# Second block: output scales as rows through a DRAM scratch, and last units worked tile by tile

## The chip, the cores and the metric

One NeuronCore of a Trainium2 chip runs the whole kernel as one program. The metric is device time in microseconds (us); the kernel before takes 2780.32 us (median of three runs, 2779.09 to 2784.46). All arithmetic is float32; a product of matrices is made of three passes of TensorE (PE) over operands split into a rounded upper part (`_hi`) and a rest (`_lo`).

## What is computed

Two transformer blocks of two layers each, over 256 tokens of width 1024. The first block has two attention branches and a dense or an expert feed-forward net; the change leaves its arithmetic alone. In the second block each layer works on the 256 tokens `x` and, in its first layer only, on 256 context tokens `xc` as well. What the change touches is how the outputs are scaled and added (the same again for `xc`, with its own `cga1` and `cga2`):

```
mod = silu(c) @ w_mod[l] + b_mod[l]                 # 6 x 1024 numbers; another set for xc
sh1, sc1, ga1, sh2, sc2, ga2 = split(mod, 6)
...
o = merge_branches(y_ml, y_ga, y_na, zg, w_branch[l], w_out[l])
x = x + ga1 * rms_norm(o, g_post_mix[l])
f = conv_ffn(modulate(rms_norm(x, g_pre_ffn[l]), sh2, sc2), w_up[l], conv_w[l], conv_b[l], w_down[l])
x = x + ga2 * rms_norm(f, g_post_ffn[l])
```

So each output has, per side (tokens, context), one scale of 1024 numbers, `ga * g_post`. It varies along the row of a token, and every one of the 128 partitions that hold tokens needs all 1024 of them.

## The kernel before

**Layout.** Tokens lie on partitions: two tiles of 128 tokens for `x` (tiles 0 and 1), two for the context (tiles 2 and 3, first layer of the second block only). A `Segment` is a product of an activation with a weight matrix. The weights come in units of 512 KB through SyncE's (SP's) DMA queue, four in flight; ScalarE (ACT) writes the rounded part of a unit (`split`, L1060), VectorE (DVE) the rest (L1579), and PE then uses the unit, three passes per tile and chunk. Every engine walks the same `plan` of steps in order, with the work of a segment's last units two units (`AHEAD`) late; semaphores tie the engines. GpSimd (POOL) walks the same plan for the few things it does: it scales a part of the normalised rows (`scale`, L989) and loads the position biases (L1020).

**The four places of the change.** The second block has `mixed_out` (the product with `w_out`, a "post" segment) and `ffn` (the convolved net) in each of its two layers. Called A to D here: A is `mixed_out` of the first layer (four tiles, units of 24 matmuls), B the end of its `ffn` (four tiles), C is `mixed_out` of the second layer (two tiles, units of 12 matmuls) and D the end of its `ffn`, which is the end of the program. In A and C the output has two halves of 512 columns (q = 0 and 1), four units each; in B and D the down product has two halves of six units, the last unit of each with one chunk instead of two.

**The scales.** `mod_cols` (L2250) works out `mod_post`, the scales with the 1024 features on partitions (128 x 8, per side, per output). They are needed as rows. So `gain_diag` (L1649) has DVE multiply the identity by each column of eight (8 instructions per side), `gain_rows` (L2712) has PE multiply a matrix of ones by each of these diagonals, which leaves the row in all partitions of a PSUM bank, and ACT copies it to SBUF in A and C (L1340; in B one bank of four, L1158). In A and C this rides on the third unit; in B and D it is in the `tail`: diagonals at the fourth down unit, rows after the ninth.

**The ends.** An output is finished as follows: ACT squares it with a running sum (`square_outputs`, L1099) and takes the root, DVE multiplies it by the scale (the weighing: L1777, L1746, L1714), inverts the root (`update`, L1667) and adds the product to `x_tm`; then `turn` normalises the new `x_tm` (ACT squares it, `token_root`, L1455; DVE inverts and scales, `root`, L2270; PE transposes, L2656) and the next segment begins. In B and D the last unit is done for all tiles before the pair of tiles 0 and 1 is added (`add_pair`, L1700), weighed as a pair and then updated tile by tile (`finish_outputs`, L1694). In C the pair is squared and weighed once the last unit is done and updated at the head of `turn` (L2306). The dense net of the first block already ends tile by tile (`use_by_tiles`, L2445, with `add_first_tile`, L1582).

Of the kernel before, what the change touches and what calls it, by code (L numbers as in the profile page):

```python
# [13 lines left out]
P = 128  # L14
D = 1024
# [197 lines left out]
def build(nc, a, out):  # L213
    ctx = ExitStack()
    with ctx:
# [76 lines left out]
        ML_LO, ML_K = 32, 32 + ML_H  # L292
        ml_both = rounded("ml_both", Y_AT, 2, 2 * T)
# [43 lines left out]
        gain_diag_ready = sem("gain_diag_ready")  # L337
        gains_made = sem("gains_made")
        gains_saved = sem("gains_saved")
# [58 lines left out]
                 "o_squared": 0, "o_halfway": 0, "o_added": 0, "og": 0, "o_inverse": 0, "gains": 0, "gains_saved": 0, "mods": 0,  # L398
# [220 lines left out]
        def gains(which, diag, sides, dst=None):  # L619

            step = Step("gains", dict(count), which=which, diag=diag, sides=sides, dst=dst)
            took(gains=1, gains_saved=0 if dst is None else 1)
            return step
# [102 lines left out]
        def second_layer(l, before, ctx_turned):  # L726
# [129 lines left out]
            took(o_squared=nq, o_halfway=nq, og=2 * nq)  # L856
# [13 lines left out]
            seg.gains = gains(1, diag, nq // TT)  # L870
# [3 lines left out]
            took(o_squared=nq, og=nq, o_added=nq // TT, o_inverse=0 if nq == TT else 1, gains_saved=0 if nq == TT else 1)  # L874
# [22 lines left out]

        last_gain = view(FREE + 4096, NT)
# [72 lines left out]
        def _(pool):  # L971
# [55 lines left out]
        def _(act):  # L1027
# [71 lines left out]
            def square_outputs(seg, q, i, tiles, crossed=False):  # L1099

                n = seg.gains.at["o_squared"] + q * (seg.tiles // 2) + i
# [16 lines left out]
                ins.then_inc(o_squared, 1)  # L1118

# [25 lines left out]
            def tail(seg, it, j):  # L1145
# [3 lines left out]
                if j == seg.down_at + 9:  # L1149
                    act.wait_ge(seg.sig.results_saved, seg.result(it, FB) + 1)  # L1150
                    if seg.gains is None:
                        square_first(seg)
                    else:
                        for i in range(seg.tiles // 2):
                            square_outputs(seg, 0, i, [seg.o[:, 2 * i + t, 0:NT] for t in range(2)])
                        if seg.tiles > TT:
                            act.wait_ge(gains_made, seg.gains.at["gains"] + 1)
                            nc.scalar.activation(last_gain, ps[:, 7, :], ACT.Copy).then_inc(gains_saved, 1)  # L1158

            def save_half(seg, j, i):  # L1160
# [3 lines left out]
                if seg.evac in ("residual", "branch"):  # L1164
                    return
# [146 lines left out]
            def step(st, k):  # L1312
# [137 lines left out]
            def square_rest(seg, i):  # L1450

                act.wait_ge(o_added, seg.gains.at["o_added"] + i + 1)
# [47 lines left out]
            def turn(st):  # L1500
# [5 lines left out]
                if outputs:  # L1506
                    square_rest(st.seg, 0)
# [28 lines left out]
            for st in plan:  # L1536
# [10 lines left out]
                elif st.kind == "post":  # L1547
                    square_rest(st.seg, 0)
# [7 lines left out]
        def _(dve):  # L1556
# [31 lines left out]
            def save(seg, it, j):  # L1588
# [20 lines left out]
                elif q >= FB:  # L1609
                    if seg.tile is None or q == FB or it < seg.iters - 1:  # L1610
# [5 lines left out]
                    if seg.tile is not None and q > FB and it == seg.iters - 1:  # L1616
# [32 lines left out]
            def gain_diag(st, sides):  # L1649

                for s in range(sides):
                    for c in range(DC):
                        ins = nc.vector.tensor_scalar(st.diag[:, s, c, :], ident[:, :], mod_post[:, st.which, c, s:s + 1], None,
                                                      ALU.mult)
                ins.then_inc(gain_diag_ready, 1)

            def gain_row(seg, i, q):

                if seg.gains.dst is None and i and q:
                    return last_gain.unsqueeze(1).to_broadcast([P, 2, NT])  # L1660
                if seg.gains.dst is None:
                    return ps[:, 4 + 2 * i + q:5 + 2 * i + q, :].to_broadcast([P, 2, NT])
                return seg.gains.dst[:, i, q * NT:(q + 1) * NT]

            def update(seg, t, rest):

                root = rms[:, O_ROOT + t:O_ROOT + t + 1]  # L1667
                dve.wait_ge(o_squared, seg.gains.at["o_squared"] + seg.tiles // 2 + t // 2 + 1)
                if rest is not None:
                    dve.wait_ge(og_done, seg.gains.at["og"] + seg.tiles // 2 + t // 2 + 1)  # L1670
# [14 lines left out]
            def outer_inverse(seg):  # L1685

                dve.wait_ge(o_squared, seg.gains.at["o_squared"] + seg.tiles)
                if not seg.paced:
                    dve.wait_ge(og_done, seg.gains.at["og"] + seg.tiles)
# [3 lines left out]
            def finish_outputs(seg, it):  # L1693

                add_pair(seg, 0)
                weigh_pair(seg, 0)
                for t in range(TT):
                    update(seg, t, rest_of(seg))

            def add_pair(seg, i):  # L1700

                b = 4 * ((FB + 1) % 2)
                o = seg.o[:, 2 * i:2 * i + 2, NT:D]
                nc.vector.tensor_tensor(o, ps[:, b + 2 * i:b + 2 * i + 2, :], o, ALU.add).then_inc(o_added, 1)
                dve.wait_ge(o_added, seg.gains.at["o_added"] + i + 1)
# [3 lines left out]
            def weigh_pair(seg, i):  # L1709

                if i:
# [1260 lines left out]
```

## Time and profile before

| | us |
|---|---|
| median of three runs | 2780.32 |
| the profiled execution | 2781.0 |
| its span between first and last instruction | 2779.2 |
| PE busy | 2644.3 (95%) |
| DVE busy | 1677.7 (60%) |
| ACT busy | 1384.8 (50%) |
| POOL busy | 94.8 (3%) |
| DMA, mean over the span | 160 GB/s |

A timeline line gives the start and the length of an instruction (or of a run of equal ones, with their count), its engine, its line in the kernel, its output and inputs, and in brackets how long the engine sat idle before it and what released it. The ends of matmuls are modelled, so the time that a run of matmuls takes from the others is read from start to start.

### The profile page before, as it was taken

What the parts mean: (1) busy time and instruction counts of PE and PEld (TensorE: products, weight loads), DVE (VectorE), ACT (ScalarE), POOL (GpSimd) and SP (SyncE); (2) the same over time, 40 slices, a digit from 0 to 9 for tenths busy, and PEclk for the clock granted to TensorE, in tenths of its full rate; (3) what the DMA queues carried; (4) which work ended last, traced back from release to release, by engine and by line L of the source; (5) the groups of instructions that cost most, each with busy time, mean ns of one, the idle gap of its engine ahead of it and who ended that gap; (6) DMA issues with size and microseconds to landing.
All of it is one profiled execution on the core that took longest, in us unless ns stands there. A gap on an engine that the chain in (4) does not pass through costs nothing.

```text
span 2779.2 us, 40667 instructions
## 1 busy us (share of the span) xinstructions
PE 2644.3 (95%) x14804; PEld 2147.7 (77%) x14804; DVE 1677.7 (60%) x2560; ACT 1384.8 (50%) x2245; POOL 94.8 (3%) x104
## 2 busy tenths in 40 slices
PE   8999999998999999899999998999999899999998
PEld 7768888676888888688876777777777678667997
DVE  5754445756999998354645545553454456456766
ACT  5644335654777776434345344432333544455654
POOL 2000001000000000000000100000000110010000
PEclk9999999999999999899999999999999899999999
DMA  7439795435999997322321213544552234334464
GB/s 227 135 121 275 244 304 161 132 117 176 322 333 322 320 327 267 95 69 69 87 83 58 74 56 99 151 145 136 152 157 79 82 108 121 94 104 129 144 184 142
DMA packets 352458, 444.87 MB, mean 160 GB/s; under 512 B 19616, under 2 KB 197920, under 8 KB 352288
## 3 DMA queue, kind: packets, MB, share of 16 engines
q1 hardware_dynamic: 349792, 435.44, 49.6%
q0 software_dynamic: 2208, 6.79, 0.8%
q8 instruction: 108, 1.77, 0.3%
q14 instruction: 62, 0.51, 0.1%
q10 hardware_dynamic: 288, 0.36, 0.0%
HBM read 441.48 MB, written 1.05 MB: 159 GB/s over the span
## 4 chain that ended last, share of the span: by engine, by line
PE 82%; DVE 8%; ACT 6%; issue 4%; POOL 0%; DVEq 0%; ACTq 0%; POOLq 0%
PE ps L2441 21%; PE ps L2489 17%; PE ps L2428 15%; PE ps L2502 8%; PE ps L2493 4%; PE ps L2510 2%; PE ps L2813 2%; PE ps L2824 2%; ACT w_hi L1060 2%; PE ps L2844 2%; PE ps L2700 2%; PE ps L2810 1%; PE ps L2528 1%; DVE w_lo L1579 1%; PE ps L2382 1%
## 5 line engine op out<-in xcount | busy, mean ns | idle before, releaser
L1579 DVE TENSOR_TENSOR w_lo<-raw,w_hi 128x1024 fp32r<-128x1024 f32 (+1 forms) x578 | 683.6, 1199 | 493.8 <-ACT w_hi L1060 431.3
L1060 ACT ACTIVATE w_hi<-raw 128x1024 fp32r<-128x1024 f32 (+1 forms) x578 | 585.3, 1029 | 251.5 <-PE ps L2441 120.3
L2489 PE MATMUL ps<-w_hi,h_hi 128*128 128x512 f32 (+1 forms) x992 | 403.6, 409 | 11.5 <-DVE h_lo L2051 3.9
L2489 PE MATMUL ps<-w_hi,h_lo 128*128 128x512 f32 (+1 forms) x992 | 379.5, 385 | 0.0
L2428 PE MATMUL ps<-h_hi,w_hi 128*128 128x256 f32 (+1 forms) x1008 | 301.4, 324 | 16.4 <-ACT w_hi L1060 11.3
L2502 PE MATMUL ps<-w_lo,h_hi 128*128 128x512 f32 (+1 forms) x992 | 297.6, 384 | 0.0
L2428 PE MATMUL ps<-h_lo,w_hi 128*128 128x256 f32 (+1 forms) x1008 | 296.7, 320 | 0.0
L2489 PEld LDWEIGHTS ps<-w_hi,h_hi 128*128 128x128 f32 x992 | 187.2, 189 | 70.2 <-issue 33.2
L2428 PEld LDWEIGHTS ps<-h_hi,w_hi 128*128 128x128 f32 x1008 | 192.2, 191 | 49.4 <-ACT w_hi L1060 15.3
L2502 PEld LDWEIGHTS ps<-w_lo,h_hi 128*128 128x128 f32 x992 | 183.0, 188 | 39.5
L2489 PEld LDWEIGHTS ps<-w_hi,h_lo 128*128 128x128 f32 x992 | 187.2, 189 | 29.2 <-issue 1.0
L2441 PE MATMUL ps<-w_hi,act_hi 128*128 128x512 f32 x526 | 207.5, 394 | 0.0
L1579 DVE TENSOR_TENSOR w_lo<-arena,w_hi 128x1024 fp32r<-128x1024 f32 (+1 forms) x192 | 201.5, 1083 | 7.6 <-ACT w_hi L1060 7.2
L2441 PE MATMUL ps<-w_hi,act_lo 128*128 128x512 f32 x526 | 205.0, 390 | 0.0
L2428 PEld LDWEIGHTS ps<-h_lo,w_hi 128*128 128x128 f32 x1008 | 192.4, 191 | 12.8
L1060 ACT ACTIVATE w_hi<-arena 128x1024 fp32r<-128x1024 f32 (+1 forms) x192 | 175.3, 947 | 23.5 <-PE ps L2441 23.0
L2428 PE MATMUL ps<-h_hi,w_lo 128*128 128x256 f32 (+1 forms) x1008 | 177.2, 318 | 0.0
L2428 PEld LDWEIGHTS ps<-h_hi,w_lo 128*128 128x128 f32 x1008 | 149.8, 191 | 13.1
L2441 PE MATMUL ps<-w_lo,act_hi 128*128 128x512 f32 x526 | 149.1, 394 | 0.6
L2441 PE MATMUL ps<-w_hi,h_hi 128*128 128x512 f32 (+1 forms) x384 | 145.7, 379 | 2.1 <-issue 1.5
L1398 ACT ACTIVATE arena<-ps,att 128x512 f32<-128x512 f32 (+2 forms) x128 | 72.8, 569 | 145.3 <-DVE att L2139 145.3
L2441 PE MATMUL ps<-w_hi,h_lo 128*128 128x512 f32 (+1 forms) x384 | 142.8, 372 | 0.0
(312 smaller groups left out, 4209.8 us busy)
## 6 DMA issues: line engine op xcount, KB each, us to landing
raw<-in_w_in SPq DMA_DIRECT2D x196, 512.0 KB, 3.7
arena<-in_w_mod SPq DMA_DIRECT2D x96, 512.0 KB, 5.2
raw<-in_w_up SPq DMA_DIRECT2D x88, 512.0 KB, 4.4
raw<-in_w_gu_exp SPq DMA_DIRECT2D x64, 512.0 KB, 5.4
arena<-in_w_gu_exp SPq DMA_DIRECT2D x64, 512.0 KB, 4.9
arena<-in_w_gu_exp SPq DMA_DIRECT2D x64, 384.0 KB, 3.9
arena<-in_w_dn_exp SPq DMA_DIRECT2D x48, 512.0 KB, 6.3
raw<-in_w_gu_dense SPq DMA_DIRECT2D x44, 512.0 KB, 7.6
```

The lines of the kernel that those rows point to most:

```text
L1060: nc.scalar.activation(w_hi[:, half, 0:n], place[:, 0:n], ACT.Copy).then_inc(seg.sig.hi_ready, 1)
L1398: nc.scalar.activation(prob[:, i0 % 2, 0:nk], z, ACT.Exp, bias=att[:, i0 % 2:i0 % 2 + 1], accum_out=att[:, 2 + i0 % 2:3 + i0 % 2]).then_in ...
L1579: nc.vector.tensor_tensor(w_lo[:, half, 0:n], place[:, 0:n], w_hi[:, half, 0:n].bitcast(F32), ALU.subtract).then_inc(seg.sig.lo_ready, 1)
L2428: ins = mm(dst, w[:, f0:f0 + wide], x[:, k + c, 0:seg.N], start=upper and k + c == 0 and x is ah, stop=not upper and k + c == DC - 1)
L2441: ins = mm(dst, x, w[:, c * width:(c + 1) * width], start=upper and opens and c == 0 and x is xh, stop=not upper and closes and c == m - 1)
L2489: ins = mm(ps[:, 2 * h + p % 2, 0:width], x[:, k + c, p * P:(p + 1) * P], wh[:, c * width:(c + 1) * width], start=opens and c == 0 and x i ...
L2493: ins = mm(ps[0:wide, 2 * h + p % 2, 0:seg.N], wh[:, f0:f0 + wide], x[:, k + c, 0:seg.N], start=opens and c == 0 and x is ah, stop=False)
L2502: ins = mm(ps[:, 2 * h + p % 2, 0:width], ah[:, k + c, p * P:(p + 1) * P], wl[:, c * width:(c + 1) * width], start=False, stop=last and no ...
L2510: ins = mm(ps[0:wide, 2 * h + p % 2, 0:seg.N], wl[:, f0:f0 + wide], ah[:, k + c, 0:seg.N], start=False, stop=last)
L2700: ins = mm(ps[0:wide, bank, cols_], w[:, f0:f0 + wide], x[:, k + c, cols_], start=begins and kind == 0, stop=ends and kind == 2)
L2813: ins = mm(z[:, lo:hi], e["q"], e["k"][:, lo:hi], start=lo == 0 and not adds, stop=hi == nk)
L2824: ins = nc.tensor.transpose(ps[:, bank, c * P:(c + 1) * P], prob[:, i0 % 2, c * P:(c + 1) * P], ident[:, :])
```

## The change

It does three things.

The scales go another way. POOL writes `mod_post` (128 partitions x 32 numbers) to a DRAM scratch `post_rows` whose last axis is the feature within a column of 128 (`save_post`, once per layer, when `mod_cols` is done: at the end of the dense net of the first block for the first layer, in B for the second). It reads each row back into all 128 partitions (`load_gains`: one transfer per side, 512 KB, in runs of 512 bytes), before A to D: in A and C once the last attention item is done, in B and D once the last activation of the `ffn` is done. Diagonals, row products and ACT's copies go away; whoever weighs waits on `gains_loaded`, and `mod_cols` of the second layer waits until the first layer's scales are saved.

The last unit of B and D is used tile by tile (`use_by_tiles`, now for two or four tiles). DVE adds tile 0 while PE works on the next, ACT squares each tile alone (`square_tile`), and weighing and update go tile by tile. Tiles 2 and 3 of B are still a pair.

The last unit of C likewise: ACT squares tile 0 when PE is done with it, then DVE weighs and updates it (`weigh_by_tiles`); the updates leave `turn`. A's end stays as it is.

```diff
+        post_rows = nc.dram_tensor("post_rows", (DEPTH, 2, DC, 2, P), F32, kind="Internal").ap()
...
-            diag = view(FREE + 4096, 2, DC, P)
             outs = mixed_out(a["w_out_2"][l], nq, under[1], evac="post", o=o, spare=view(Y_AT + 2560, 2, 512))
...
-            outs.gains = gains(0, diag, nq // TT, view(FREE + 6144, 2, D))
-            for k in range(2):
-                outs.ride.setdefault(1 + k, []).append((outs.gains, k))
+            outs.gains = gains(0, l, nq // TT, view(FREE + 6144, 2, D))
+            if nq == TT:
+                outs.tile = count["tile"] + 1
...
-            seg.gains = gains(1, diag, nq // TT)
+            seg.gains = gains(1, l, nq // TT, view(FREE + 4096, 2, D))
...
+            seg.tile = count["tile"] + 1
...
+            def load_gains(seg):
+
+                st = seg.gains
+                if seg.paced:
+                    pool.wait_ge(pv_done, st.at["item"])
+                else:
+                    pool.wait_ge(act_done, seg.at["act"] + seg.iters * FB)
+                pool.wait_ge(post_saved, 16 * (st.l + 1))
+                for s in range(st.sides):
+                    pool.dma_start(st.dst[:, s, :].rearrange("p (c q) -> p c q", q=P), post_rows[st.l, st.which, :, s, :].partition_broadcast(P))\
+                        .then_inc(gains_loaded, 16)
+
+            def save_post(st):
+
+                pool.wait_ge(mods_done, st.at["mods"] + 1)
+                pool.dma_start(post_rows[st.l].rearrange("i c s p -> p (i c s)"), mod_post.rearrange("p i c s -> p (i c s)"),
+                               allow_slow_non_contiguous=True).then_inc(post_saved, 16)
+
             for st in plan:
+                if st.kind == "segment" and st.seg.gains is not None:
+                    load_gains(st.seg)
+                if st.kind == "segment" and st.seg.tail is not None and st.seg.tail.rows is not None:
+                    save_post(st.seg.tail)
...
+            def square_tile(seg, t, x, ready):
+
+                act.wait_ge(*ready)
+                act.wait_ge(o_squared, seg.gains.at["o_squared"] + seg.tiles // 2 + t)
+                at = O_SUM + t
+                settled(nc.scalar.activation(seg.spare[:, t, :], x, ACT.Square, accum_out=rms[:, at:at + 1]))
+                nc.scalar.activation(rms[:, O_ROOT + t:O_ROOT + t + 1], rms[:, at:at + 1], ACT.Sqrt, scale=1.0 / D,
+                                     bias=rms[:, O_FIRST + t:O_FIRST + t + 1]).then_inc(o_squared, 1)
...
+                if seg.evac == "post" and seg.tile is not None and q == 1:
+                    square_tile(seg, 0, ps[:, 2 * h, :], (tile_done, seg.tile))
+                    square_tile(seg, 1, ps[:, 2 * h + 1, :], (seg.sig.units_used, seg.unit(0, j) + 1))
+                    return
...
-                elif st.kind == "gains" and k == 1:
-                    act.wait_ge(gains_made, st.at["gains"] + 1)
-                    for s in range(st.sides):
-                        ins = nc.scalar.activation(st.dst[:, s, :], ps[:, 4 + 2 * s:6 + 2 * s, :].rearrange("p b n -> p (b n)"), ACT.Copy)
-                    ins.then_inc(gains_saved, 1)
...
             def finish_outputs(seg, it):
 
-                add_pair(seg, 0)
-                weigh_pair(seg, 0)
+                b, added = 4 * ((FB + 1) % 2), seg.gains.at["o_added"]
                 for t in range(TT):
+                    if t < seg.tiles - 1:
+                        dve.wait_ge(tile_done, seg.tile + t)
+                    else:
+                        dve.wait_ge(seg.sig.units_used, seg.unit(it, seg.n - 1) + 1)
+                    o = seg.o[:, t, NT:D]
+                    nc.vector.tensor_tensor(o, ps[:, b + t, :], o, ALU.add).then_inc(o_added, 1)
+                if seg.tiles == TT:
+                    dve.wait_ge(o_added, added + TT)
+                    dve.sem_inc(seg.sig.results_saved, 1)
+                for t in range(TT):
+                    dve.wait_ge(o_added, added + t + 1)
+                    nc.vector.tensor_tensor(rest_of(seg)[:, t, :], seg.o[:, t, NT:D], seg.gains.dst[:, 0, NT:D], ALU.mult).then_inc(og_done, 1)
                     update(seg, t, rest_of(seg))
...
+            def weigh_by_tiles(seg, h):
+
+                at = seg.gains.at
+                dve.wait_ge(gains_loaded, at["gains"] + 16 * seg.gains.sides)
+                for t in range(TT):
+                    if t == 0:
+                        dve.wait_ge(tile_done, seg.tile)
+                    dve.wait_ge(o_squared, at["o_squared"] + 2 + t)
+                    nc.vector.tensor_tensor(seg.o[:, t, NT:D], ps[:, 2 * h + t, :], gain_row(seg, 0, 1), ALU.mult).then_inc(og_done, 1)
+                    dve.wait_ge(og_done, at["og"] + 3 + t)
+                    if t:
+                        dve.sem_inc(half_saved[h], 1)
+                    update(seg, t, None)
...
             def mod_cols(st):
                 dve.wait_ge(mods_turned, st.at["mods"] + 1)
+                if st.l:
+                    dve.wait_ge(post_saved, 16 * st.l)
...
-                if st.seg is not None and st.seg.paced and st.seg.tiles == TT:
-                    for t in range(TT):
-                        update(st.seg, t, None)
...
-            def gain_rows(st):
-
-                pe.wait_ge(gain_diag_ready, st.at["gains"] + 1)
-                for s in range(st.sides):
-                    for c in range(DC):
-                        ins = mm(ps[:, 4 + 2 * s + c // 4, (c % 4) * P:(c % 4 + 1) * P], ones[:, :], st.diag[:, s, c, :],
-                                 start=True, stop=True)
-                ins.then_inc(gains_made, 1)
```

## Rows read from the trace of the kernel before

**Rows 1.** The page, part 4: the chain that ended last, by engine.

```profile
PE 82%; DVE 8%; ACT 6%; issue 4%; POOL 0%; DVEq 0%; ACTq 0%; POOLq 0%
```

**Rows 2.** Chain that ended last, in time: start us, length us, what, count.

```profile
1691.45 3.58 PE ps L2717 x32
...
2131.14 3.57 PE ps L2717 x32
...
2551.35 1.78 PE ps L2717 x16
...
2761.23 1.78 PE ps L2717 x16
2763.01 6.85 PE ps L2441 x30
```

**Rows 3.** Timeline of PE, DVE and ACT around the middle of A.

```profile
1702.60 0.47 PE L2489 MATMUL ps<-w_hi,h_hi 128*128 128x512 f32 x1 [2.10 <-DVEq L1781]
...
1697.98 1.23 DVE L1579 TENSOR_TENSOR w_lo<-raw,w_hi 128x1024 fp32r<-128x1024 f32 x1 [8.07 <-ACT w_hi L1060]
...
1699.84 0.60 ACT L1107 ACTIVATE arena<-ps 128x512 f32<-128x512 f32 x1 [1.31 <-DVE arena L1777]
...
1700.87 1.28 ACT L1136 ACT_TABLE_LOAD   x1
```

**Rows 4.** Timeline of DVE, then PE, at the end of B.

```profile
2146.08 1.23 DVE L1579 TENSOR_TENSOR w_lo<-raw,w_hi 128x1024 fp32r<-128x1024 f32 x1 [4.54 <-PE ps L2441]
2148.38 1.22 DVE L1704 TENSOR_TENSOR arena<-ps,arena 128x1024 f32<-128x1024 f32 x1 [1.07 <-PE ps L2441]
...
2153.91 0.75 DVE L1683 SCALAR_TENSOR_TENSOR x_tm<-arena,rms,x_tm 128x512 f32<-128x512 f32 x1
...
2155.38 0.45 PE L2656 MATMUL ps<-ident,arena 128*128 128x128 f32 x1 [7.03 <-DVE arena L2275]
```

**Rows 5.** Timeline of ACT, then DVE, at the end of C.

```profile
2566.81 0.60 ACT L1107 ACTIVATE arena<-ps 128x512 f32<-128x512 f32 x1 [2.06 <-PE ps L2502]
...
2568.26 0.48 ACT L1116 ACTIVATE rms<-rms 128x1 f32<-128x1 f32 x2
...
2570.50 1.28 DVE L1678 SCALAR_TENSOR_TENSOR x_tm<-arena,rms,x_tm 128x1024 f32<-128x1024 f32 x1
```

**Rows 6.** Timeline of PE, then DVE, in D.

```profile
2761.07 1.95 PE L2717 MATMUL ps<-arena,ones 128*128 128x128 f32 x16
2762.77 0.48 PE L2441 MATMUL ps<-w_hi,act_hi 128*128 128x512 f32 x1
...
2769.89 1.23 DVE L1704 TENSOR_TENSOR arena<-ps,arena 128x1024 f32<-128x1024 f32 x1 [5.02 <-PE ps L2441]
...
2775.42 0.74 DVE L1683 SCALAR_TENSOR_TENSOR x_tm<-arena,rms,x_tm 128x512 f32<-128x512 f32 x1
```

**Rows 7.** Timeline of DVE at the end of the first block's dense net.

```profile
423.17 0.17 DVE L2266 TENSOR_TENSOR mod_post<-mod,cols 128x16 f32<-128x16 f32 x1
...
444.86 0.69 DVE L1586 TENSOR_TENSOR x_tm<-ps,x_tm 128x512 f32<-128x512 f32 x1 [1.94 <-PE ps L2460]
```

**Rows 8.** Timeline: ACT at A's last attention item, DVE at D's last activation.

```profile
1647.83 0.28 ACT L1430 ACTIVATE y_hi<-ps 128x128 fp32r<-128x128 f32 x1
...
2744.45 0.42 DVE L1824 TENSOR_TENSOR act_lo<-arena,act_hi 128x256 fp32r<-128x256 f32 x1 [0.48 <-ACT act_hi L1225]
```

**Rows 9.** DMA issues: output<-input, queue, count, KB each, median us to landing.

```profile
arena<-in_position_bias POOLq DMA_DIRECT2D x16, 256.0 KB, 3.1
```

**Rows 10.** Timeline of POOL: one bias load, and its work after the dense net.

```profile
1594.41 0.72 POOL L1020 DMA_DIRECT2D arena<-in_position_bias  x1
...
447.38 4.51 POOL L989 TENSOR_SCALAR arena<-x_tm,rms 128x256 f32<-128x256 f32 x4 [217.43 <-DVE arena L2275]
```

**Rows 11.** Stretches: length, busy time per engine (count), granted clock, DMA share, GB/s.

```profile
420.00:430.00 10.00, 10.00 (x48) 8.26 (x47) 4.93 (x16) 3.52 (x4) 0.00 (x0) 1.00 0.65 194
...
652.00:653.00 1.00, 1.00 (x6) 0.84 (x5) 0.00 (x0) 0.85 (x1) 0.00 (x0) 1.00 0.28 16
```

More of the change, by code:

```diff
@@ L1099, in square_outputs @@
             def square_outputs(seg, q, i, tiles, crossed=False):
-                n = seg.gains.at["o_squared"] + q * (seg.tiles // 2) + i
+                n = seg.gains.at["o_squared"] + q * (seg.tiles // 2) + (2 * i if q and not seg.paced else i)
                 act.wait_ge(o_squared, n)
@@ L1609, in save @@
                 elif q >= FB:
-                    if seg.tile is None or q == FB or it < seg.iters - 1:
+                    if q == FB or it < seg.iters - 1:
                         dve.wait_ge(seg.sig.units_used, seg.unit(it, j) + 1)
@@ L1615, in save @@
                         return
-                    if seg.tile is not None and q > FB and it == seg.iters - 1:
+                    if seg.gains is None and q > FB and it == seg.iters - 1:
                         add_first_tile(seg, b, half)
@@ L1647, in save @@
                     ins.then_inc(seg.sig.results_saved, 1)
-            def gain_diag(st, sides):
-                for s in range(sides):
-                    for c in range(DC):
-                        ins = nc.vector.tensor_scalar(st.diag[:, s, c, :], ident[:, :], mod_post[:, st.which, c, s:s + 1], None,
-                                                      ALU.mult)
-                ins.then_inc(gain_diag_ready, 1)
-            def gain_row(seg, i, q):
[L1659 to L1663, printed above, removed]
+            def gain_row(seg, i, q):
+                row = seg.gains.dst[:, i, q * NT:(q + 1) * NT]
+                return row if seg.paced else row.unsqueeze(1).to_broadcast([P, 2, NT])
             def update(seg, t, rest):
                 root = rms[:, O_ROOT + t:O_ROOT + t + 1]
-                dve.wait_ge(o_squared, seg.gains.at["o_squared"] + seg.tiles // 2 + t // 2 + 1)
+                if seg.tile is None:
+                    dve.wait_ge(o_squared, seg.gains.at["o_squared"] + seg.tiles // 2 + t // 2 + 1)
+                else:
+                    dve.wait_ge(o_squared, seg.gains.at["o_squared"] + seg.tiles // 2 + t + 1)
                 if rest is not None:
-                    dve.wait_ge(og_done, seg.gains.at["og"] + seg.tiles // 2 + t // 2 + 1)
+                    dve.wait_ge(og_done, seg.gains.at["og"] + seg.tiles // 2 + t + 1)
                 settled(nc.vector.reciprocal(root, root))
@@ L1735, in tail @@
                     return
-                if j == seg.down_at + 3 and seg.gains is not None:
-                    dve.wait_ge(act_done, seg.at["act"] + seg.iters * FB)
-                    gain_diag(seg.gains, seg.tiles // TT)
                 if j == seg.down_at + 4 and st.rows is not None:
@@ L1752, in save_half @@
                 if seg.evac not in ("residual", "branch", "post"):
+                    return
+                if seg.evac == "post" and seg.tile is not None and q == 1:
+                    weigh_by_tiles(seg, h)
                     return
@@ L2115, in stream @@
                 for j in range(AHEAD):
-                    if seg.next and not seg.routes and not (seg.tile is not None and j == AHEAD - 1):
+                    if seg.next and not seg.routes and not (seg.tile is not None and seg.gains is None and j == AHEAD - 1):
                         split(seg.next, 0, j)
@@ L2447, in use_by_tiles @@
                 q, k, m, opens, closes, width, source = seg.units[j]
-                for t in range(TT):
+                for t in range(seg.tiles):
                     dst = ps[:, 4 * (q % 2) + t, 0:width]
@@ L2454, in use_by_tiles @@
                                      stop=False)
-                    if t == TT - 1:
+                    if t == seg.tiles - 1:
                         ins.then_inc(seg.sig.hi_used, 1)
@@ L2731, in tail @@
                     ins.then_inc(mods_turned, 1)
-                if j == seg.down_at + 8 and seg.gains is not None:
-                    pe.wait_ge(seg.sig.results_saved, seg.result(it, FB) + 1)
-                    gain_rows(seg.gains)
             fullest_now = []
```

53 lines of the change are left out of this document (23 added, 30 removed).

## The prediction

> **What bounds the kernel now.** I read the page's chain first: PE carries 82% of the chain that ended last [rows 1], so in most places an instruction taken from PE is time taken from the end, and one taken from another engine is not. Then I read the chain in order of time for the lines that go: the products that spread the scales (L2717) stand on it in all four places, with 3.58, 3.57, 1.78 and 1.78 us [rows 2]. They are no gap filler; PE went through weight units right before and right after them. Last I read the timelines around A to D for the places where PE sits idle: 2.10 us in the middle of A, waiting for DVE [rows 3], 7.03 us at the end of B [rows 4], a like pause at the end of C, and the tail after the last matmul of D [rows 6]. The second part of the change works on the last three, the first part on the first.
>
> The sum is made against the profiled execution, 2781.0 us (span 2779.2); it lies 0.7 us above the median 2780.32, and I take the difference off at the end. A measurement of this kernel can tell about 0.2% (5.6 us) from no change.
>
> **Part 1: the row products leave PE.** The chain charges 3.58 + 3.57 + 1.78 + 1.78 = 10.71 us. These lengths hold a little of the modelled end; from start to start D's sixteen take 2762.77 - 2761.07 = 1.70 instead of 1.78 [rows 6]. Scaled by 1.70/1.78 the four are 10.23; I take **-10.3 us** (bounds -10.7 and -10.2). For this PE must find the next unit's weights ready earlier by that much. Weight parts are made two units ahead (at 6.85/30 = 0.228 us a matmul [rows 2] a unit of 24 is 5.5 us in A and B, one of 12 is 2.7 us in C and D), so I charge nothing; if that cover were gone, the wait would eat up to 1.7 us in C and D and 3.5 us in A and B.
>
> DVE's 48 diagonals and ACT's copies go too. Neither engine bounds these stretches, so by themselves they are worth nothing, with one exception in **A's middle**. There the first half's outputs must leave PSUM before PE may go on. ACT's squaring of a second tile came at 1699.84 after 1.31 us of waiting for DVE's weighing, and DVE was late because it was still on a weight part (1697.98, 1.23 us) that ACT had handed over late, since ACT stood waiting for the row products (DVE idle 8.07 us before, for ACT) [rows 3]. Without them the weight part is made during the unit before, and squaring and weighing start together. The 1.31 us go but for a semaphore's step: **-1.2 us**. What is late next is ACT itself (two squares, a table load of 1.28 us [rows 3], a root): PE's wait shrinks from 2.10 to about 0.9 us and does not vanish. Bounds: 0, if DVE finds other work there, to -2.1.
>
> **Part 2: the ends.** Let E be the end of PE's last matmul. A tile of a one-chunk unit is three matmuls, so 0.68 us. One 512-wide add from PSUM takes DVE 0.69 [rows 7], a pair 1.22 [rows 4]; a 512-wide update is 0.75 [rows 4]. Two squares with their sums take ACT 2568.26 - 2566.81 = 1.45, so 0.72 each, and two roots 0.48 [rows 5]. That an add starts while PE is still on the next tile is seen in the dense net of the first block [rows 7].
>
> D: before, the add starts at E = 2769.89 and the last update ends at 2775.42 + 0.74 = 2776.16, E + 6.3 [rows 6]. After: add of tile 0 from E - 0.64 to E + 0.05, of tile 1 to E + 0.74; weighing of tile 0 (0.69, and 0.1 for its waits) to E + 1.55, while ACT has squared tile 0 from E + 0.1 and rooted it by E + 1.3, so DVE does not wait; inverse 0.2, two updates to E + 3.2; the same for tile 1 (0.7 + 0.2 + 1.4) to E + 5.5. **-0.8 us**.
>
> B: before, E = 2148.38, tile 1's update ends at 2153.91 + 0.75 = 2154.66, E + 6.3, and PE goes on at 2155.38 [rows 4]. After, tiles 0 and 1 are done at E - 2.0 and E - 1.4, but DVE is on the next segment's weight part until 2147.3, E - 1.1 [rows 4], and that stays in its order. So the adds run from E - 1.1 to E + 0.3, tile 0 is weighed and updated by E + 2.6, tile 1 by E + 4.9. **-1.4 us**. Bounds: 0 to -2.4 (no weight part in the way).
>
> C: before, ACT starts at E = 2566.81 with both squares, and tile 1's update ends at 2570.50 + 1.28 = 2571.78, E + 5.0 [rows 5]. After, tile 0 is done six matmuls (1.36 us) earlier; its root is there at E - 0.15; DVE weighs to E + 0.6 and updates to E + 2.1; tile 1 is weighed to E + 2.8 (its root came at E + 1.2), inverted, updated to E + 4.3. **-0.7 us**; bounds 0 and -1.2.
>
> Sum of the ends -2.9, and A -1.2.
>
> **Part 3: what is added.** *Loads of the rows.* A and B load two rows, C and D one, each 512 KB. The nearest row is POOL's bias load, 256 KB in 3.1 us [rows 9]; twice the bytes is 6.2 us a row at most, 12.4 for two. In A POOL may start after the last attention item (1647.83 [rows 8]) and the first half's outputs are ready at about 1699.84 - 1.3 - 3.5 = 1695 in the new time: 47 us. B and C have less than that and more than D. The tightest is D: from 2744.87 (the last activation product [rows 8]) to the weighing near 2761 [rows 6], 16 us. Hidden in all four; DVE's new wait on them costs 0, and behind it in D's queue stands only the last weight part. What loses is the weight stream, by 512 KB at 194/0.65 = 298 GB/s [rows 11], under 2 us, and units are ahead by more than that. I take 0; bounds 0 and +1.5.
>
> *The saves.* Each writes 4,096 single numbers of 4 bytes. The first is issued right after `mod_post` (423.17 + 0.17 [rows 7]), the second in B, where PE has twice the work per unit and the engines are freer. Nobody waits for them until A. They take time in two ways. On the DMA engines, the nearest row by size of run is the router's weights, 512 runs of 32 bytes, 0.28 of 1 us of all sixteen engines [rows 11]; eight times that is 2.2 us. From 420 to 430 the engines are busy to 0.65 [rows 11], so about 8 us are free until 447; I take 0, and +1.5 if a write costs four times as much as a read. On POOL, the writing of descriptors: 256 runs hold it for 0.72 us [rows 10], so 4,096 hold it for at most 11.5 us, and POOL has nothing to do until 447.38 [rows 10]. I take 0.
>
> The page "DMA: Bandwidth & Descriptors" of the Trainium skill speaks against this save: by its "Rules for kernel authors" a last dimension that is strided becomes one descriptor per element, to be rearranged instead. By the floor in its section "Bandwidth" (about 10.5 ns per packet) a save would last some 43 us as an estimate, where the router's row [rows 11] gives 2.2; the sum would be the same by either as long as nobody waits for the save.
>
> **Sum.** -10.3 - 1.2 - 2.9 = -14.4. From 2781.0 this is 2766.6; less the 0.7 to the median, **2765.9 us**.
>
> **Rivals.**
>
> *The ends give nothing, and only PE's products go* (part 2 of the change does not do what it says). For it: each tile now needs its own chain of add, square, root, weighing, inverse and update between two engines, and the pair form shared one wait; DVE's own work is the same length, only split. Against it: the dense net's end [rows 7]. Time: 2780.3 - 10.3 = 2770, with A's 1.2 left or not.
>
> *The products hid a wait.* PE comes 1.7 to 3.5 us earlier to a unit whose parts ACT and DVE have not made, or whose weights are late beside the row's load. Against it: the two units of lead. If half of part 1 goes back and A's 1.2 with it, -5.2 - 2.9 = -8.1: 2772; if nine tenths, -4: 2776.
>
> *POOL is held by a save* (the other side). POOL is free from 423.3 and must scale rows at 447.4 [rows 7, 10]; PE's transposes wait for that. Its price is what a save takes beyond 24 us, so it decides from 24/4,096 = 5.9 ns per number on, twice the 2.8 ns that the bias load bounds. The whole gain is gone at (24 + 14.4)/4,096 = 9.4 ns, and at 12 ns (49 us) the kernel takes 2780.3 - 14.4 + 25 = 2791. For it: no row shows POOL writing thousands of descriptors. Against it: the 0.72 us hold a fixed part, so the cost per run is less than 2.8 ns.
>
> *More than forecast*: A's wait vanishes (0.9 more), B's weight part steps aside (1.0), C gives 1.2 (0.5): 2763.
>
> **Chances.** Forecast (2764 to 2768) 0.60; ends give nothing 0.17; a hidden wait 0.10, of it 0.04 still faster by over 0.2% and 0.06 not; POOL held 0.07; more 0.06. Faster 0.60 + 0.17 + 0.04 + 0.06 = 0.87, same 0.06, slower 0.07. The range takes in the ends, the bounds of the saves and loads (+3) on the rival at 2770, and the spread of the runs (1.2) under 2763: 2761.5 to 2773.
>
> **What would show it.** L2717, L1653, L1340 and L1158 are gone. PE starts a unit right behind the one before at the four places; a new wait there names the hidden one. PE's pause in A's middle is near 0.9 us. In B PE idles 5.5 instead of 7.03 us; in D the last update ends 5.5 us after the last matmul. POOL's two saves last under 12 us, and its work near 447 starts when DVE releases it. If instead DVE's first weighing in D waits for the load, or ACT's `split` waits for weight transfers near 425 to 445, the free costs of part 3 were wrong.

## The result and the profile after

| | before | after |
|---|---|---|
| median, 12 runs each, us | 2781.22 | 2775.86 |
| lowest and highest, us | 2777.93, 2784.7 | 2774.31, 2778.2 |
| profiled execution, us | 2781.0 | 2776.01 |
| its span, us | 2779.2 | 2774.2 |

The ratio is 0.9981, with a 95% interval of 0.9973 to 0.9989. The change gains 5.4 us, where I had forecast 14.4 and a range that ends at 2773.0. The sign was right, the size was not.

First the chain that ended last, by engine, from the page of the kernel after.

```profile
PE 82%; DVE 8%; ACT 6%; issue 4%; DMA 1%; DVEq 0%; ACTq 0%
```

Against [rows 1], POOL and POOLq are gone, and there is a term for DMA. The chain in order of time shows where it stands (start, length, what):

```profile
421.01 4.60 PE ps L2486 x20
...
426.77 1.24 DVE w_lo L1611
...
428.03 19.08 DMA raw<-in_w_dn_dense
...
447.13 1.07 ACT w_hi L1082
...
448.24 4.40 PE ps L2486 x12
```

A weight transfer of the first block's dense net ends last for 19.08 us, in a place whose computation the change does not touch. What is new there is the first save. Timelines of POOL, ACT and PE after (start, length, engine, line, operation, output and input; in brackets the idle time before and what released it):

```profile
423.96 1.79 POOL L1021 DMA_DIRECT2D post_rows<-mod_post  x1 [193.97 <-DVE mod_post L2314]
455.83 0.92 POOL L989 TENSOR_SCALAR arena<-x_tm,rms 128x256 f32<-128x256 f32 x1 [30.07 <-DVE arena L2323]
...
438.43 1.06 ACT L1082 ACTIVATE w_hi<-raw 128x1024 fp32r<-128x1024 f32 x1 [7.16 <-DMA raw<-in_w_dn_dense]
447.13 1.58 ACT L1082 ACTIVATE w_hi<-raw 128x1024 fp32r<-128x1024 f32 x2 [4.58 <-DMA raw<-in_w_dn_dense]
...
439.54 0.50 PE L2486 MATMUL ps<-w_hi,act_hi 128*128 128x512 f32 x1 [0.80 <-ACT w_hi L1082]
448.24 0.80 PE L2486 MATMUL ps<-w_hi,act_hi 128*128 128x512 f32 x1 [5.69 <-ACT w_hi L1082]
455.87 0.30 PE L2698 MATMUL ps<-ident,arena 128*128 128x128 f32 x1 [1.86 <-DVE arena L2323]
```

POOL is held for 1.79 us only, and DVE releases it at 455.83, as it did at 447.38 [rows 10]: POOL is not the culprit. ACT's `split` waits 7.16 and 4.58 us for weights, PE waits 0.80 and 5.69 us for ACT, and PE starts the next norm 8.5 us later than before (455.87; before, PE and POOL started together, 447.38 [rows 10]). 6.5 of it are the two waits. The rest, about 2 us, fits PE's slow restart: the matmul at 448.24 takes 0.80 us. Stretches (length, busy time per engine with count, granted clock, DMA share, GB/s), three of the kernel after and then one of the kernel before, and the DMA issues of the kernel after from 420 to 460 us (count, KB each, median us from issue to landing):

```profile
420.00:430.00 10.00, 10.00 (x48) 8.27 (x47) 4.90 (x16) 3.56 (x4) 1.79 (x1) 1.00 0.70 185
430.00:440.00 10.00, 9.20 (x41) 7.33 (x40) 3.46 (x4) 2.63 (x4) 0.00 (x0) 1.00 0.49 18
...
448.00:449.00 1.00, 0.76 (x2) 0.67 (x3) 0.78 (x1) 0.71 (x2) 0.00 (x0) 0.50 1.03 342
```

```profile
430.00:440.00 10.00, 10.00 (x46) 8.28 (x45) 6.09 (x6) 6.71 (x11) 0.00 (x0) 1.00 0.58 170
```

```profile
raw<-in_w_dn_dense SPq DMA_DIRECT2D x3, 512.0 KB, 13.8
raw<-in_w_dn_dense SPq DMA_DIRECT2D x1, 256.0 KB, 17.1
post_rows<-mod_post POOLq DMA_DIRECT2D x1, 16.0 KB, 19.9
```

The 16 KB of the save take 19.9 us to land. While they drain, the weight stream moves 18 GB/s from 430 to 440, where it moved 170 in the kernel before. Right after the pause the granted clock is 0.50, the lower level of 1.2 GHz.

Now A to D, on PE, where the gain should be. Timeline of PE after: A (two rows), the end of B, C (two rows).

```profile
1695.91 0.50 PE L2534 MATMUL ps<-w_hi,h_hi 128*128 128x512 f32 x1 [1.41 <-DVE h_lo L2099]
1707.89 0.47 PE L2534 MATMUL ps<-w_hi,h_hi 128*128 128x512 f32 x1 [0.80 <-DVEq L1829]
...
2155.15 0.45 PE L2698 MATMUL ps<-ident,arena 128*128 128x128 f32 x1 [5.05 <-DVE arena L2323]
...
2547.67 0.50 PE L2534 MATMUL ps<-w_hi,h_hi 128*128 128x512 f32 x1 [1.41 <-DVE h_lo L2099]
2569.36 0.44 PE L2698 MATMUL ps<-ident,arena 128*128 128x128 f32 x1 [5.06 <-DVE arena L2323]
```

A's middle: 2.10 [rows 3] became 0.80 us. B's end: 7.03 [rows 4] became 5.05. C's end went from 5.86 to 5.06. The waits of 1.41 us for `h_lo` are new; before, A had none there and C 0.27. For C the rows of PE before, which stand nowhere above:

```profile
2548.31 0.50 PE L2489 MATMUL ps<-w_hi,h_hi 128*128 128x512 f32 x1 [0.27 <-DVE h_lo L2051]
2572.63 0.45 PE L2656 MATMUL ps<-ident,arena 128*128 128x128 f32 x1 [5.86 <-DVE arena L2275]
```

D, timelines of PE and DVE after:

```profile
2765.19 0.39 PE L2505 MATMUL ps<-w_lo,act_hi 128*128 128x512 f32 x1
...
2764.94 1.37 DVE L1726 TENSOR_TENSOR arena<-ps,arena 128x512 f32<-128x512 f32 x2 [3.73 <-PE ps L2505]
...
2770.44 0.74 DVE L1707 SCALAR_TENSOR_TENSOR x_tm<-arena,rms,x_tm 128x512 f32<-128x512 f32 x1
```

The last matmul ends at 2765.58, the last update at 2771.18: 5.6 us behind it, where it was 6.3 [rows 6].

Why PE waits for `h_lo` is in the code, not in the new operations. The last four (in C two) transposes of `mixed_out` ride beside PE's parts of a unit, and `beside` cuts the unit's list of steps evenly over the parts. The first step of the scales (DVE's diagonals) stood last in that list. Without it the list is one shorter, so with four tiles the transposes moved from parts 1 and 2 to parts 1 and 3, with two tiles from part 0 to part 1. The last one now comes a part later, and PE needs what ACT and DVE make of it at once for the next unit.

So there are two suspects for the missing 9 us: the first save (8.5) and the riding (1.41 + 1.14 = 2.5).

### The profile page after: what moved, and what is told of

Read it like the earlier page. It is cut to its first block, busy times and chain, and to the rows that moved or that the text cites. A ratio compares the mean times of both kernels' runs of the same rounds, so it can differ in the third digit from the quotient of the medians.

```text
span 2774.2 us, 40432 instructions
## 1 busy us (share of the span) xinstructions
PE 2633.7 (95%) x14708; PEld 2139.0 (77%) x14708; DVE 1669.2 (60%) x2516; ACT 1381.6 (50%) x2241; POOL 103.5 (4%) x112
## 4 chain that ended last, share of the span: by engine, by line
PE 82%; DVE 8%; ACT 6%; issue 4%; DMA 1%; DVEq 0%; ACTq 0%
PE ps L2486 20%; PE ps L2534 17%; PE ps L2473 15%; PE ps L2547 8%; PE ps L2538 4%; PE ps L2555 2%; PE ps L2843 2%; PE ps L2854 2%; ACT w_hi L1082 2%; PE ps L2742 2%; PE ps L2874 2%; PE ps L2840 1%; PE ps L2573 1%; DVE w_lo L1611 1%; PE ps L2427 1%
```

## The experiments

**The save, moved to a quiet place.** POOL issues each save after the position biases of the next layer.

```diff
                 if st.kind == "segment" and st.seg.tail is not None and st.seg.tail.rows is not None:
-                    save_post(st.seg.tail)
+                    unsaved.append(st.seg.tail)
...
                         nc.gpsimd.tensor_tensor(buf, buf, window[:, :, :], ALU.add).then_inc(bias_ready, 1)
+                    if unsaved:
+                        save_post(unsaved.pop())
```

> Only the place of the two saves of the scales is changed: POOL issues each after the position biases of the next layer (about 1607 us for the first), not right after the scales are made in the dense net's tail (423.96 us). Theory S (the first save's 4,096 writes of 4 bytes hold up the weight transfers: in the profile after, 18 GB/s from 430 to 440 us, and PE restarts 8.5 us later at 455.87): the restart comes back to about 447.4, the weights of the dense net land in under 6 us again, and the kernel takes 2775.9 - 8.5 = 2767.4 us, ratio to the kernel before 0.995. It would be less good if the save now holds up something at 1607 to 1627. Rival R (the loss is the riding steps and the ends, and the tail's delay is given back later anyway): 2774 to 2776, no change from the kernel after.

Measured: 2767.37 us (2762.48 to 2771.22), ratio 0.9954 (0.9941 to 0.9968). The forecast of theory S was met. The stretch, the weight transfers and the restart of this kernel, in the dense net's tail:

```profile
430.00:440.00 10.00, 10.00 (x46) 8.29 (x45) 6.59 (x6) 6.71 (x11) 0.00 (x0) 1.00 0.60 180
```

```profile
raw<-in_w_dn_dense SPq DMA_DIRECT2D x4, 512.0 KB, 4.5
raw<-in_w_dn_dense SPq DMA_DIRECT2D x1, 256.0 KB, 2.6
```

```profile
447.89 0.30 PE L2701 MATMUL ps<-ident,arena 128*128 128x128 f32 x1 [1.87 <-DVE arena L2326]
```

180 GB/s again, 4.5 us a transfer, and PE restarts at 447.89. The save itself is only a little faster where it lies now (16.6 instead of 19.9 us), and it still slows its neighbours. DMA issues of this kernel from 1597 to 1613 us:

```profile
raw<-in_w_branch SPq DMA_DIRECT2D x1, 512.0 KB, 12.1
post_rows<-mod_post POOLq DMA_DIRECT2D x1, 16.0 KB, 16.6
```

The weight transfer beside it takes 12.1 us, and PE shows no wait there: the price was paid out of cover.

The first save can be seen in the queues too. DMA queues from 430 to 440 us (packets, MB, share of 16 engines), first of the kernel after, then of this one:

```profile
q1 hardware_dynamic: 89, 0.18, 49.2%
```

```profile
q1 hardware_dynamic: 1455, 1.80, 59.8%
```

49.2% of 160 engine-us are 78.7; over 89 packets, the record of a weight packet lasts 0.88 us on average. In the undisturbed stretch it is 95.7/1455 = 0.066 us. Why a packet lasts so long beside the save, no run here shows. So the DMA share hardly fell while the bytes fell tenfold: a high share is no sign of work done, and a moderate one no sign of room.

**The same bytes at the old place, in 128 runs.**

```diff
-                pool.dma_start(post_rows[st.l].rearrange("i c s p -> p (i c s)"), mod_post.rearrange("p i c s -> p (i c s)"),
-                               allow_slow_non_contiguous=True).then_inc(post_saved, 16)
+                pool.dma_start(post_rows[st.l].rearrange("i c s p -> (i c s p)").rearrange("(p n) -> p n", n=4 * DC), mod_post.rearrange("p i c s -> p (i c s)"))\
+                    .then_inc(post_saved, 16)
```

> The save at its old place and of the same 16 KB, but each partition writes one run of 128 bytes (128 runs instead of 4,096 single numbers). The scratch then holds the scales in another order, so the rows that are loaded are other values: this kernel's outputs differ from the reference, its work does not. Theory S1 (the number of separate writes is what holds up the weights): the transfer lands in under 3 us, the dense tail is as before, and the kernel takes 2775.9 - 8.5 = 2767.4 us. Rival S2 (it is the place, any software-issued transfer there holds the weight transfers up): the loss stays, 2774 to 2776.

Measured: 2767.24 us (2764.64 to 2770.81), ratio 0.9954 (0.994 to 0.9967). Timeline of POOL and DMA issues of this kernel:

```profile
424.62 0.62 POOL L1021 DMA_DIRECT2D post_rows<-mod_post  x1 [193.95 <-DVE mod_post L2314]
```

```profile
raw<-in_w_dn_dense SPq DMA_DIRECT2D x4, 512.0 KB, 4.5
post_rows<-mod_post POOLq DMA_DIRECT2D x1, 16.0 KB, 3.4
```

Same engine, queue, place and bytes; the weights are undisturbed. (The rows that are loaded from this scratch hold other values; the work is the same.) So it is the cutting into 4,096 writes of 4 bytes that holds them up, and neither the place alone nor POOL's queue as such. Count and size of the writes change together here, and this run does not tell them apart.

**Half the writes at the old place, half behind the biases.**

```diff
-                    save_post(st.seg.tail)
+                    save_post(st.seg.tail, 0)
+                    unsaved.append(st.seg.tail)
...
+                    if unsaved:
+                        save_post(unsaved.pop(), 1)
```

> Half of the save stays in the dense net's tail (the scales of the mixing output, 2,048 writes of 4 bytes), the other half goes behind the position biases. Theory S with a cover: the whole save lands in 19.9 us and cost 8.5, so weights held ahead cover some 11.4 us; half the save lasts about 10 us and hides whole: 2767.4 us, PE's restart near 447.4, no wait of ACT for the dense net's weights over 1 us on PE's path. Rival: the loss goes with the number of writes, 8.5/2 = 4.2 us: 2771.6 us, restart near 451.6.

Measured: 2768.69 us (2766.76 to 2770.44), ratio 0.9947 (0.9934 to 0.9961). DMA issues from 420 to 480 us, then timelines of ACT and PE of this kernel:

```profile
raw<-in_w_dn_dense SPq DMA_DIRECT2D x4, 512.0 KB, 8.0
post_rows<-mod_post POOLq DMA_DIRECT2D x1, 8.0 KB, 12.3
```

```profile
436.43 1.06 ACT L1086 ACTIVATE w_hi<-raw 128x1024 fp32r<-128x1024 f32 x1 [4.56 <-DMA raw<-in_w_dn_dense]
...
448.00 0.30 PE L2702 MATMUL ps<-ident,arena 128*128 128x128 f32 x1 [1.86 <-DVE arena L2327]
```

2,048 writes land in 12.3 us. The weights come late (8.0 us), ACT waits 4.56 us, and PE does not: it restarts at 448.00. By time the interval of the ratio holds both forecasts (2767.4 and 2771.6 us); PE's restart decides. The loss is not in proportion to the number of writes: the weights held ahead cover at least the 12.3 us of this transfer, and the 19.9 us of the whole save are more than they cover.

**Both saves doubled.** A second copy to a scratch that nobody reads, right behind the first.

```diff
                 pool.dma_start(post_rows[st.l].rearrange("i c s p -> p (i c s)"), mod_post.rearrange("p i c s -> p (i c s)"),
                                allow_slow_non_contiguous=True).then_inc(post_saved, 16)
+                pool.dma_start(post_again[st.l].rearrange("i c s p -> p (i c s)"), mod_post.rearrange("p i c s -> p (i c s)"),
+                               allow_slow_non_contiguous=True).then_inc(post_saved, 16)
```

> The save is done twice in the same place, the second time to another scratch that nobody reads (8,192 writes in the dense net's tail, and as many in B). Theory S with a cover: no cover is left, so the second 4,096 writes cost their whole 19.9 us: 2775.9 + 20 = 2796 us, PE's restart near 476, and in B, where 4,096 were hidden, some 16 us more of writes now reach PE, up to +10: 2796 to 2806. Rival (a fixed price for one disturbance): 2776 to 2778. Rival (loss goes with the number): 2775.9 + 8.5 = 2784.

Measured: 2782.72 us (2778.13 to 2790.96), ratio 1.0 (0.999 to 1.0009); the profiled execution took 2788.1. Timeline of PE at the dense net's tail and at the end of B, and DMA issues of this kernel from 420 to 480 us:

```profile
459.23 0.80 PE L2489 MATMUL ps<-w_hi,act_hi 128*128 128x512 f32 x1 [17.40 <-ACT w_hi L1085]
...
2165.11 0.45 PE L2701 MATMUL ps<-ident,arena 128*128 128x128 f32 x1 [5.06 <-DVE arena L2326]
```

```profile
post_rows<-mod_post POOLq DMA_DIRECT2D x1, 16.0 KB, 20.8
post_again<-mod_post POOLq DMA_DIRECT2D x1, 16.0 KB, 33.8
```

Every number that I expected here was off. The second copy, issued 1.8 us behind the first, ends 1.8 + 33.8 - 20.8 = 14.8 us after it, not 19.9; PE waits 17.4 us, and the next norm starts about 11.5 us later than in the kernel after (POOL, 467.32 against 455.83). By medians the price is 6.9 us, in the profiled execution 12.1; the runs spread over 13 us. The median lies nearest to the rival by number (2784 us), against which the half save spoke. In B even 8,192 writes cost nothing that PE shows: the pause there is 5.06, as with one save (5.05). A unit there gives PE twice the work, so its weights may have the slack that the dense tail lacks; this reason is argued, not tested. The direction (more writes, longer wait) holds; a simple rule for the price does not.

**The save at the start of the second block.**

```diff
-                    save_post(st.seg.tail)
+                    unsaved.append(st.seg.tail)
+                if st.kind == "bias" and unsaved:
+                    save_post(unsaved.pop())
```

> The save waits only until the norm at the start of the second block (issued near 1136 us) where the weights come at 78 to 106 GB/s, more than the 36 to 80 GB/s at 1600 to 1640 where the late save lay and less than the 170 to 200 of the dense tail. Theory: how many microseconds of weights are ahead decides; at 80 to 106 GB/s 512 KB last PE 5 to 6.5 us, and the units ahead cover the 17 to 20 us of the save in part: 2767.4 (whole cover) to 2772 (5 us of wait for weights on ACT between 1140 and 1160). Rival: only the dense tail is sensitive: 2767.4.

Measured: 2767.66 us (2765.51 to 2772.77), ratio 0.9949 (0.9936 to 0.9963): no new wait of ACT for weights between 1130 and 1200 us. The place behind the norm is as good as the quiet one. It is no test of a busy stretch, as the expectation took it to be: the save is issued at 1126.89 us, and from 1130 to 1140 us the kernel before moves only 31 GB/s, so there was little to hold up.

**The riding put back.**

```diff
             outs.gains = gains(0, l, nq // TT, view(FREE + 6144, 2, D))
+            for place, step in zip([(1, 0)] if nq == TT else [(1, 1), (1, 2)], outs.ride.pop(1)):
+                outs.ride.setdefault(place, []).append(step)
```

> Only the places of the last transposes of mixed_out are put back: with four tiles beside parts 1 and 2 of unit 1 (the kernel after: 1 and 3, since the list they are cut from became shorter), with two tiles beside part 0 (after: part 1). Theory T (the later transposes make PE wait for DVE's h_lo, 1.41 us at 1695.91 and 1.41 instead of 0.27 us near 2547.7): these waits fall to 0.3 or less and the kernel takes 2775.9 - 2.5 = 2773.4 us. Rival: the waits only move to the pause at each end of mixed_out (A's middle, C's end), and the time stays within 0.5 us of 2775.9.

Measured: 2774.25 us (2770.66 to 2781.22), ratio 0.9978 (0.9969 to 0.9987). In the trace the wait in A is gone and C's is 0.27 again, and nothing of it comes back at the pauses (A's middle 0.81, B 5.05, C 5.07). By time 1.6 us by the medians; the interval overlaps that of the kernel after, so the time alone would not show it.

**Part 1 alone**: the scratch and the loads, with pairs at the ends as before. The diff is the change without `weigh_by_tiles`, `square_tile`, the new `finish_outputs` and the tile-by-tile use of the last unit.

> The kernel before with part 1 alone: scales through the scratch and broadcast loads, no diagonal products, but the last units end in pairs as before. If part 2 (tile by tile) is worth what the two traces suggest (B 2.1, C 0.9, D 0.9; C's is what is left after its new wait), this kernel takes 2775.9 + 3.9 = 2779.8 us, 0.5 % at most from the kernel before, since the first save's 8.5 us and the riding steps' 2.5 us eat the 10.3 us of the products. Rival: the ends give nothing, then it equals the kernel after, 2776. A third: the ends cost, then it is below 2775.

Measured: 2780.93 us (2775.9 to 2786.11), ratio 0.9996 (0.9987 to 1.0005). Timeline of PE of this kernel: the dense net's tail, the ends of B and C.

```profile
451.82 0.79 PE L2434 MATMUL ps<-w_hi,act_hi 128*128 128x512 f32 x1 [8.54 <-ACT w_hi L1077]
...
2160.75 0.45 PE L2646 MATMUL ps<-ident,arena 128*128 128x128 f32 x1 [7.04 <-DVE arena L2268]
...
2574.17 0.45 PE L2646 MATMUL ps<-ident,arena 128*128 128x128 f32 x1 [5.86 <-DVE arena L2268]
```

The pauses are those of before, 7.04 and 5.86, so all that B and C gained at their ends belongs to part 2. The two side effects eat what the products gave: in its place, part 1 alone is worth nothing that the runs can tell.

**Part 1 alone without its side effects**: that kernel with the late saves and the riding put back.

> Part 1 alone, without its two side effects: the kernel of the second run (pairs at the ends, as before) with the saves behind the position biases and the last transposes of mixed_out riding where they did. Theory: what is left of part 1 is the row products (10.3 us) and A's middle (PE's wait there 0.8 instead of 2.10 us, 1.3): before - 11.6 us, 2769.6 to 2771 depending on the runs of before, ratio 0.9958; and with tile by tile ends (the fifth run, 2766.8) it is 3.6 us more, by the pauses at B and C (7.04 to 5.05 and 5.86 to 5.06 us) and the tail of D. Rival (the products hid a wait for weights): some new wait for w_hi or w_lo stands at the four places, and the gain is 5 to 8 us.

Measured: 2770.94 us (2768.62 to 2771.05), ratio 0.995 (0.9936 to 0.9963), 12.9 us by the medians (before beside it 2783.79); the interval is 10.3 to 17.8 us of that. The chain that ended last in this kernel, at B from 2118 to 2142 us and at D from 2740 to 2772 us (start, length, what, count; the long rows of each):

```profile
2117.97 23.13 PE ps L2439 x102
...
2739.94 19.96 PE ps L2439 x88
```

Where the row products stood between the units [rows 2], PE now goes on without a break, at 0.227 us a matmul. PE has no new wait for weights at any of the four places; A's middle is 0.80.

**Both repairs in the whole change**, saves behind the biases and riding put back.

> Both repairs together: the saves wait until the position biases of the next layer are in, and the last transposes of mixed_out ride where they did before. Late saves alone gave 2767.4 us. Theory: the two causes are independent, so 2767.4 - 2.5 (the two waits for h_lo of 1.41 and 1.14 us) = 2764.9 us; by the medians so far (riding alone 2774.25 against 2775.9) at least 1.6 less, 2765.7. Rival: the riding's gain is given back at the pauses behind it: 2767.4.

Measured: 2766.77 us (2765.46 to 2768.29), ratio 0.994 (0.9926 to 0.9953). This lies between the theory (2764.9) and its rival (2767.4), so the time does not decide between them. Each against the runs of before beside it, this kernel gains 16.1 us (before 2782.82) and the clean part 1 12.9, so the tile-by-tile ends are worth 3.2 us by the medians, where the intervals of the two ratios overlap; the pauses say 3.5. Against the late saves alone (0.9954) the riding's share lies within the intervals again; in the trace its two waits are gone as before, and the pauses do not grow for it (A's middle 0.81, B 5.06, C 5.07).

**The riding in the first block too**, where `mixed_out` had always had the late last transpose.

```diff
             spread(second, [(outs, 0), (outs, 1)])
+            for place, step in zip([(1, 0)] if tiles == TT else [(1, 1), (1, 2)], outs.ride.pop(1)):
+                outs.ride.setdefault(place, []).append(step)
```

> The fifth kernel with the same riding in the first block too, where its mixed_out had always the wait for h_lo that the change brought to the second: 1.41 us at 208.97 and at 651.27 in the profile of the fifth. Theory: they fall to 0.3, so 2766.8 - 2.2 = 2764.6 us. Rival: PE then waits at the next norm for the same steps of DVE, 2766.8.

Measured: 2764.29 us (2762.56 to 2767.11), ratio 0.9931 (0.9918 to 0.9945). Timeline of PE, the kernel with both repairs and then this one:

```profile
208.97 0.50 PE L2539 MATMUL ps<-w_hi,h_hi 128*128 128x512 f32 x1 [1.41 <-DVE h_lo L2104]
```

```profile
206.61 0.51 PE L2539 MATMUL ps<-w_hi,h_hi 128*128 128x512 f32 x1 [0.27 <-DVE h_lo L2104]
```

The wait falls as told, and so does the one in the second layer of that block (1.41 to 0.28). The medians differ by 2.5 us, with intervals that overlap. This is the fastest version, 19.5 us below the runs of before beside it.

## Why the prediction missed

| term, us | forecast | found |
|---|---|---|
| row products leave PE | -10.3 | with A's middle -12.9 (-17.8 to -10.3) |
| A's middle | -1.2 | -1.3 |
| ends of B, C, D | -1.4, -0.7, -0.8 | -2.0, -0.8, -0.7 |
| riding of `mixed_out` | not seen | +2.5 |
| loads of the rows | 0 | 0, no wait of PE |
| saves | 0 (to +1.5) | +8.5 |

With -10.3 for the products the found terms add up to -10.3 - 1.3 - 3.5 + 2.5 + 8.5 = -4.1; the profiled executions differ by -5.0. The remaining 0.9 us is not assigned.

*Part 1, the row products.* Right. PE goes from one weight unit to the next, and the rival of a hidden wait falls: the clean part 1 shows no new wait of PE for weights. That this rival's time for nine tenths lost, 2776, is almost the measured one is chance; the loss has another cause. Together with A's middle its size is known only to lie between 10.3 and 17.8 us, which holds the 11.5 that I forecast. A's middle shrank to 0.80 us, near the 0.9 that I gave.

*What part 1 also moved.* Missed. I listed what the step issued, on PE, DVE and ACT, and not that its being in a list set the place of its neighbours. The two waits of 1.41 us follow from that list alone; putting the places back takes them away.

*Part 2, the ends.* Right, with B mis-sized: 2.0 instead of 1.4 us. DVE's weight part still stands ahead of the adds, as assumed, but both end earlier against the last matmul than I put them. DVE, then PE, at the end of B after:

```profile
2147.49 1.23 DVE L1611 TENSOR_TENSOR w_lo<-raw,w_hi 128x1024 fp32r<-128x1024 f32 x1 [4.21 <-PE ps L2486]
2148.63 1.28 DVE L1726 TENSOR_TENSOR arena<-ps,arena 128x512 f32<-128x512 f32 x2
...
2149.71 0.39 PE L2505 MATMUL ps<-w_lo,act_hi 128*128 128x512 f32 x1
```

The adds end at 2149.91, 0.2 us ahead of the matmul's end at 2150.10, where I had 0.3 behind it. The rival by which the ends give nothing falls with part 1 alone.

*Part 3, the loads.* Right. The two rows of B, 512 KB each, land in 6.6 us (median). In D, ACT waits 3.30 us for weights at 2750.08, in the time of the load, and PE shows no wait.

*Part 3, the saves.* This is the step that failed, a term put at 0 that measured +8.5 us: "eight times that is 2.2 us", "I take 0, and +1.5 if a write costs four times as much as a read". The row that I took [rows 11] was one of reads, in runs of 32 bytes. A save in writes of 4 bytes lasts 14.9 to 17.6 us in the quiet places and 19.9 to 21.4 in the dense tail, seven to ten times as long. Nor were the "about 8 us" of free engine time a bound: the stream stood almost still while the engines were busy to 0.49. And I asked who waits for the save, found nobody before A, and stopped. The right question was who shares the engines with it. My bound on POOL held (1.79 of at most 11.5 us), so the rival on that side was guarded against the wrong resource; what I named last, ACT's `split` waiting for weights near 425 to 445, is what happened.

The Trainium skill spoke against this very save: "DMA: Bandwidth & Descriptors", in "Rules for kernel authors", wants a strided last dimension rearranged so that it is contiguous. The trace agrees with this rule: 128 runs land in 3.4 us where 4,096 numbers take 19.9. From the figure in the section "Bandwidth" of the same page of the Trainium skill, about 10.5 ns a packet, I had made an estimate of 43 us by taking each number for a packet. The trace does not bear that out: it records the save as 80 packets, and measured are 16.6/4,096 = 4.1 ns a number in a quiet place and 4.9 in the tail, seven to nine times my row and less than half of that estimate. I set the rule aside with the sentence that the sum would be the same by either "as long as nobody waits for the save"; the weight queue waited.

## What to carry to other kernels

Here a transfer in thousands of tiny pieces was charged to whoever shared the DMA engines with it: look at the weight transfers that fly beside such a transfer, and ask how long their cover lasts, before asking who waits for the transfer itself. It cost nothing where the stream had slack, so move it, or write it in runs (which needs a layout that the reader of the scratch can use as well). And when a step is taken out of a list that is dealt out by position, work out the new places of those that stay.

## What was not expected of the hardware

The weight queue was not shut out, and the engines did not look full: 49.2% busy at 18 GB/s, with weight packets that last 0.88 instead of 0.066 us on average. Two saves of 4,096 numbers issued 1.8 us apart land in 20.8 and 33.8 us, less than twice one. POOL's part is small: 1.79 us for 4,096 writes, 0.62 for 128.
